# Late query units, query weights, first loads, paired norms and bf16 caches of a decoder step

**Profile.** The page is one execution under the profiler, slowest core; times in us unless marked ns, Lnnn a source line. Parts: engine busy times, 40 slices in busy tenths (PEclk is TensorE's granted clock), DMA queues, the critical chain, the costliest instruction groups (busy, mean ns, idle before and its releaser), DMA issues.

```text
span 3240.5 us, 55753 instructions; the slowest of 8 cores (3213.7 to 3240.5 us)
## 1 busy us (share of the span) xinstructions
PE 2880.1 (89%) x19524; PEld 1607.1 (50%) x19524; DVE 1358.6 (42%) x2485; ACT 1186.0 (37%) x1953; POOL 486.5 (15%) x654
## 2 busy tenths in 40 slices
PE   3999999899969999997789999979776787999997
PEld 1444665344434446663234466634455754444664
DVE  0123424566553234245211352477545656313426
ACT  1121322656553215124432152130556965322313
POOL 0011100011121111003310000056210033000000
PEclk9999999999979999999899999989888998999998
DMA  7667776355448777665544435453438866444661
GB/s 129 130 108 129 131 126 102 53 79 79 79 87 140 124 132 132 115 105 173 158 94 88 75 62 84 74 118 90 117 100 183 200 95 98 72 72 79 126 116 54
DMA packets 211133, 348.74 MB, mean 108 GB/s; under 512 B 78304, under 2 KB 143232, under 8 KB 210608
## 3 DMA queue, kind: packets, MB, share of 16 engines
q0 software_dynamic: 84304, 236.75, 44.2%
q1 hardware_dynamic: 126560, 108.44, 11.9%
HBM read 530.76 MB, written 51.10 MB: 180 GB/s over the span
## 4 chain that ended last, share of the span: by engine, by line
PE 72%; DMA 8%; DVE 7%; issue 6%; ACT 5%; SPq 2%; POOL 1%; DVEq 0%; ACTq 0%; POOLq 0%
PE psF L950 19%; PE psF L955 18%; PE psF L982 17%; DMA kscr<-k_st 3%; PE psF L2483 2%; PE psF L1004 2%; PE psF L1577 2%; DVE q_s L2560 2%; PE psF L1505 1%; DMA x<-xin 1%; DMA qscr<-q_st 1%; PE psF L1396 1%; DMA f_wup<-w_up 1%; PE psF L2851 1%; PE psF L2824 1%
## 5 line engine op out<-in xcount | busy, mean ns | idle before, releaser
L950 PE MATMUL psF<-f_h,f_wup 128*128 128x512 bf16 (+2 forms) x3520 | 699.2, 341 | 30.4 <-DMA f_wup<-w_up 13.5
L955 PE MATMUL psF<-f_h,f_wup 128*128 128x512 bf16 (+2 forms) x3520 | 693.9, 340 | 10.4 <-DVE f_g L1165 10.4
L1165 DVE TENSOR_TENSOR f_g<-psF,f_sa 128x512 bf16<-128x512 f32 (+2 forms) x440 | 258.8, 588 | 915.2 <-PE psF L955 868.9
L982 PE MATMUL psF<-f_g,f_wdn 128*128 128x512 bf16 (+2 forms) x2992 | 540.9, 343 | 7.7 <-DVE f_g L1165 7.7
L1099 ACT ACTIVATE f_sa<-psF 128x512 f32<-128x512 f32 (+2 forms) x440 | 226.3, 515 | 843.4 <-PE psF L950 826.6
L950 PEld LDWEIGHTS psF<-f_h,f_wup 128*128 128x128 bf16 x3520 | 340.3, 98 | 305.2 <-issue 49.0
L955 PEld LDWEIGHTS psF<-f_h,f_wup 128*128 128x128 bf16 x3520 | 346.3, 98 | 287.3 <-issue 21.7
L982 PEld LDWEIGHTS psF<-f_g,f_wdn 128*128 128x128 bf16 x2992 | 291.1, 98 | 250.9 <-issue 10.6
L665 DVE SCALAR_TENSOR_TENSOR x<-psF,mods,x 128x512 f32<-128x512 f32 (+2 forms) x160 | 103.0, 644 | 377.0 <-PE psF L982 343.7
L641 ACT ACTIVATE f_zq<-x 128x512 f32<-128x512 f32 (+2 forms) x140 | 76.9, 549 | 444.3 <-DVE x L665 370.9
L872 POOL DMA_DIRECT2D f_wup<-w_up x176 | 94.0, 535 | 822.9 <-PE psF L955 776.6
(11 more groups left out here) (305 smaller groups left out, 3371.4 us busy)
## 6 DMA issues: line engine op xcount, KB each, us to landing
f_wup<-w_up POOLq DMA_DIRECT2D x176, 512.0 KB, 6.8
f_wdn<-w_dn POOLq DMA_DIRECT2D x64, 704.0 KB, 7.6
ada_w<-w_ada POOLq DMA_DIRECT2D x64, 512.0 KB, 7.1
qscr<-q_st SPq DMA_DIRECT2D x96, 128.0 KB
x<-xin SPq DMA_DIRECT2D x4, 2048.0 KB, 29.6
g_w<-w_in_v POOLq DMA_DIRECT2D x8, 1024.0 KB, 12.1
g_w<-w_in_r POOLq DMA_DIRECT2D x8, 1024.0 KB, 11.4
g_w<-w_outa POOLq DMA_DIRECT2D x8, 1024.0 KB, 10.8
```

What stands on the lines that cost most here:

```text
L950: m = e.matmul(pa, lhsT=wt[:, 0, k, :], rhs=f_h[:, k, lo - h0:lo - h0 + n], start=(k == 0), stop=(k == KC - 1))
L955: m = e.matmul(pu, lhsT=wt[:, 1, k, :], rhs=f_h[:, k, lo - h0:lo - h0 + n], start=(k == 0), stop=(k == KC - 1))
L982: m = e.matmul(Y, lhsT=f_wdn[w % 2][:, kk, :], rhs=f_g[:, kk, lo - h0:lo - h0 + n], start=(kk == 0), stop=(kk == NJ - 1))
L1165: e.tensor_tensor(out=f_g[:, j, lo - h0:lo - h0 + n], in0=bank(2 + u % 2, n), in1=f_sa[u % 2][:, 0:n], op=ALU.mult).then_inc(v_g, 1)
```

**Timings so far.**

| | before |
|---|---|
| median of 3 executions | 3249.12 us (3245.63 to 3600.63) |
| profiled execution, slowest core's span | 3243.22 us, span 3240.5 us |
| TensorE busy | 2880.1 us (89%) |
| VectorE, ScalarE, GpSimd busy | 1358.6, 1186.0, 486.5 us |
| software DMA queue (GpSimd) | 236.75 MB, 44.2% of 16 engines |
| hardware DMA queue | 108.44 MB, 11.9% |
| third feed-forward layer | to about 2110 us |
| query projection ahead of attention | 2112 to 2266 us |
| attention | 2270 to 2606 us |
| output projection with sample attention | 2606 to 2748 us |

**Reference program.**

```python
def swiglu(h, w_up, w_down):
    a, u = jnp.split(h @ w_up, 2, axis=-1)
    return (jax.nn.silu(a) * u) @ w_down

def dilated_mixer(h, positions, k_ctx, v_ctx, w_q, w_out, is_prompt):
    B, T, _ = h.shape
    q = rope((h @ w_q).reshape(B, T, N_GROUPS * DIL_HEADS, DIL_HD), positions)
    q = q.reshape(B, T, N_GROUPS, DIL_HEADS, DIL_HD)
    outs, lses = [], []
    for g in range(N_GROUPS):
        dil = DIL_DILATIONS[g]              # 1, 4, 16
        steps = DIL_WINDOWS[g] // dil       # 128 in all three
        if is_prompt:
            o, lse = dilated_group_prompt(q[:, :, g], k_ctx, v_ctx, dil, steps)
        else:
            o, lse = dilated_group_sample(q[:, :, g], k_ctx, v_ctx, dil, steps, k_ctx.shape[1] - T)
        outs.append(o)
        lses.append(lse)
    w = jax.nn.softmax(jnp.stack(lses), axis=0)
    o = jnp.einsum('gbth,gbthe->bthe', w, jnp.stack(outs))
    return o.astype(h.dtype).reshape(B, T, DIL_HEADS * DIL_HD) @ w_out
```

**Change tried.**

1. The twelve late query units begin two sets later (QOFF), with four matmuls in each of four sets in place of 4, 3, 3, 3, 3; VectorE multiplies them at the same sets as before.
2. Of the eight query weight loads only four are issued at once, the others behind query units 2, 4, 8 and 10.
3. The first key, value and query loads of attention are issued by ScalarE's queue in place of SyncE's. The key loads for passes 8 and 9 (the first two of the second half) are issued at steps 25 and 29, before at 27 and 31.
4. From step 32 on, two steps share one Ln, one Exp and one multiply over 1024 columns; the accumulators then rotate over four banks.
5. The used part of both caches is cast to bf16 in DRAM by 32 DMAs on GpSimd's queue during the third feed-forward layer (two times 16 of its up-weight iterations). The sample attention's tiles are then loaded from there by SyncE; before, GpSimd's queue loaded and cast them from float32. The output weight's load comes 30 sets later.

```diff
 QSPAN = 7
-QCUT = (0, 4, 7, 10, 13, 16)
+QCUT = (0, 4, 8, 12, 16)
+QOFF = 2
...
+    cbk = nc.dram_tensor("cbk", [4, 4, 128, 1792], BF16, kind="Internal").ap()
+    cbv = nc.dram_tensor("cbv", [4, 4, 128, 1792], BF16, kind="Internal").ap()
...
                 pool_ada(e, f, hi, j)
+                if f == 2 and j >= 4 and j < 20:
+                    pool_precast(e, 16 * hi + j - 4)
...
-            e.dma_start(out=q_wp[c // 2][:, c % 2], in_=w_q_d[c]).then_inc(d_wonce[c], 16)
+            if c < 4:
+                e.dma_start(out=q_wp[c // 2][:, c % 2], in_=w_q_d[c]).then_inc(d_wonce[c], 16)
         for p in range(NQ1):
             pool_q_pair(e, p)
+            if p in (2, 4, 8, 10):
+                c = 4 + (2, 4, 8, 10).index(p)
+                e.dma_start(out=q_wp[c // 2][:, c % 2], in_=w_q_d[c]).then_inc(d_wonce[c], 16)
...
         for p in range(NQ1):
-            if p == NQ0 + 8:
-                sp_att_first(e)
             sp_q_store(e, p)
...
-        i, pos = divmod(n, QSPAN)
+        if n < QOFF:
+            return
+        i, pos = divmod(n - QOFF, QSPAN)
         p = NQ1 + i
         if p >= NQP or pos + 1 >= len(QCUT):
             return
...
+    def acc_bank(st):
+        return 4 + st % 2 if st < 32 else 4 + 2 * (st // 2 % 2) + st % 2
...
-        for i in range(4):
-            e.wait_ge(d_qst[i], 16 * 24)
-        pool_smp_load(e, 0)
-        e.wait_ge(p_vv, NSET // 2)
-        e.dma_start(out=o_w, in_=w_ob_d).then_inc(d_cstbwob, 16)
-        e.wait_ge(p_s, NSC)
-        pool_smp_load(e, 1)
-        pool_smp_load(e, 3)
-        e.wait_ge(p_vv, NSET)
-        pool_smp_load(e, 2)
+        e.wait_ge(d_ccw, 16 + 512)
+        e.wait_ge(p_vv, NSET // 2 + 30)
+        e.dma_start(out=o_w, in_=w_ob_d).then_inc(d_ccw, 16)
...
+    def pool_precast(e, i):
+
+        s, q = divmod(i // 2, 4)
+        src, dst = ((cache_k, cbk), (cache_v, cbv))[i % 2]
+        e.dma_start(out=dst[s, q], in_=src[s, q, :, 0:1792]).then_inc(d_ccw, 16)
...
+    def sp_smp_load(e, j):
+
+        s, q = divmod(j, 4)
+        e.dma_start(out=c_kt[j % NCB], in_=split_last(cbk[s, q], 2, 896)).then_inc(d_ck[j % NCB], 16)
+        e.dma_start(out=c_v[j % NCB], in_=split_last(cbv[s, q], 7, 256)).then_inc(d_ck[j % NCB], 16)
+
+    def sp_smp(e):
+
+        e.wait_ge(p_s, NSC)
+        sp_smp_load(e, 1)
+        e.wait_ge(p_vv, NSET)
+        sp_smp_load(e, 2)
+        e.wait_ge(v_nm, NSTEP)
+        sp_smp_load(e, 3)
+        for j in range(4, 16):
+            e.wait_ge(p_co, 2 * (j - 3))
+            sp_smp_load(e, j)
...
-            if st % 4 == 3 and pi + 2 < 16:
-                if pi + 2 == 8:
-                    e.wait_ge(p_qp, 1 + NQ1 + 6)
-                sp_kload(e, pi + 2)
+            if st % 4 == 3 and pi + 2 < 16 and pi + 2 not in (8, 9):
+                dma_kload(e, pi + 2)
+            elif st in (25, 29):
+                e.wait_ge(p_qp, 1 + NQ1 + 6)
+                dma_kload(e, pi + 2)
...
+            if st == 50:
+                e.wait_ge(d_ccw, 16 + 512)
+                sp_smp_load(e, 0)
...
     def act_att_n(e, st):
 
+        if st >= 32 and st % 2 == 0:
+            return
         num, den = heads(st)
-        nf = t_nf[num]
+        b = acc_bank(st)
+        nf, dn = (t_nf[num], psF[den, b, :]) if st < 32 else (t_nf2[num], psF[den, b - 1:b + 1, :])
         e.wait_ge(p_vv, 3 * st + 3)
         if st >= 1:
-            e.wait_ge(v_nm, st)
-        e.activation(out=nf, in_=psF[den, 4 + st % 2, :], func=AF.Ln).then_inc(a_nl, 1)
-        e.wait_ge(a_nl, 2 * st + 1)
+            e.wait_ge(v_nm, st if st < 32 else st - 1)
+        e.activation(out=nf, in_=dn, func=AF.Ln).then_inc(a_nl, 1)
+        e.wait_ge(a_nl, nl_no(st) - 1)
         e.activation(out=nf, in_=nf, func=AF.Exp, scale=-1.0).then_inc(a_nl, 1)
```

More of the change, by code:

```diff
@@ L251, in build_program @@
     w_ob_d = din("w_ob_d", [128, KC, 1024])
-    cache_k = din("cache_k_d", [4, KC, 128, 2048])
-    cache_v = din("cache_v_d", [4, 4, 128, 16, 256])
+    cache_k = din("cache_k_d", [4, 4, 128, 4096])
+    cache_v = din("cache_v_d", [4, 4, 128, 4096])
     w_in_qk = din("w_in_qk", [128, KC, 1024])
@@ L317, in build_program @@
     d_const = sem("d_const")
-    d_cstbwob = sem("d_cstbwob")
+    d_ccw = sem("d_ccw")
     d_wada = [sem("d_wada0"), sem("d_wada1")]
@@ L540, in build_program @@
     q_cs1 = at("q_cs1", 84480, [128, 2, 1040], F32)
+    oT23 = at("oT23", 16640, [128, 2, KC, 512], BF16)
     oT = {0: at("oT0", 0, [128, KC, 512], BF16), 512: at("oT1", 8192, [128, KC, 512], BF16),
-          T: at("oTs", 16384, [128, KC, 16], BF16),
-          1024: at("oT2", 16640, [128, KC, 512], BF16), 1536: at("oT3", 24832, [128, KC, 512], BF16)}
+          T: at("oTs", 16384, [128, KC, 16], BF16), 1024: oT23[:, 0], 1536: oT23[:, 1]}
     t_P16 = [at("t_P16%d" % i, 33280 + i * 2048, [128, 16, 64], BF16) for i in range(2)]
@@ L552, in build_program @@
     t_msk = at("t_msk", 131712, [128, 1664], BF16)
+    t_nf2 = at("t_nf2", 125568, [128, 2, 512], F32)
     t_kb = [at("t_kb%d" % i, 45568 + i * 4096, [128, T], BF16) for i in range(2)]
@@ L887, in pool_ffn @@
                 if f == 0 and hi == 0 and j == 2:
-                    e.dma_start(out=cstb, in_=cstb_d).then_inc(d_cstbwob, 16)
+                    e.dma_start(out=cstb, in_=cstb_d).then_inc(d_ccw, 16)
                 pool_ada(e, f, hi, j)
+                if f == 2 and j >= 4 and j < 20:
+                    pool_precast(e, 16 * hi + j - 4)
             for c in range(KC):
@@ L968, in pe_ffn @@
             if f == 0 and hi == 0:
-                e.wait_ge(d_cstbwob, 16)
+                e.wait_ge(d_ccw, 16)
             if (f, hi) == (3, 1):
@@ L2662, in pool_smp, with dma_kload, dma_vload @@
         e.tensor_tensor(out=mk(c_pg[u % 2], [c_pg[u % 2].ap[0], (4, 16), (1, 4)]), in0=tmp, in1=grp[2], op=ALU.add).then_inc(g_cg, 1)
-    def sp_kload(e, pi):
+    def dma_kload(e, pi):
         src = kscr[pi % 8]
         e.dma_start(out=t_k(pi), in_=src[:, 0:1024] if pi < 8 else src).then_inc(d_kt[pi % 2], 16)
-    def sp_vload(e, pi, part):
+    def dma_vload(e, pi, part):
         vt = t_v(pi)
@@ L2686, in sp_vload, with dma_qload @@
             e.dma_start(out=vt[:, i0:i0 + n2, :], in_=src).then_inc(d_vpm[pi % 2], 16)
-    def sp_qload(e, st):
+    def sp_smp_load(e, j):
[12 more added lines that the diff above has]
+            sp_smp_load(e, j)
+    def dma_qload(e, st):
         c, w, hh = att_step(st)
@@ L2691, in sp_qload, with dma_qload16 @@
         e.dma_start(out=mk(dst, [dst.ap[0], (1, 1024)]), in_=qscr[w, c, hh * 64:hh * 64 + 64, 0:1024]).then_inc(d_qz[st % 4], 16)
-    def sp_qload16(e, hs, b, s_):
+    def dma_qload16(e, hs, b, s_):
         half, c, hh = hs // 16, hs % 16 // 2, hs % 2
@@ L2698, in sp_qload16 @@
         e.dma_start(out=split_last(dst, 2, 256), in_=src).then_inc(s_, 16)
[L2700 to L2718, removed]
     def sp_att(e):
@@ L2722, in sp_att @@
             e.wait_ge(p_s, b + 1)
-            sp_qload16(e, 2, b, d_qz[2 + b])
+            dma_qload16(e, 2, b, d_qz[2 + b])
         for st in range(NSTEP):
@@ L2731, in sp_att @@
             if nx < NSTEP:
-                sp_qload(e, nx)
+                dma_qload(e, nx)
             if nx < 62:
-                sp_qload16(e, nx // 2 + 1, nx % 2, d_qz[nx % 4])
-            if st % 4 == 3 and pi + 2 < 16:
-                if pi + 2 == 8:
-                    e.wait_ge(p_qp, 1 + NQ1 + 6)
-                sp_kload(e, pi + 2)
+                dma_qload16(e, nx // 2 + 1, nx % 2, d_qz[nx % 4])
+            if st % 4 == 3 and pi + 2 < 16 and pi + 2 not in (8, 9):
[3 more added lines that the diff above has]
+                dma_kload(e, pi + 2)
             elif st % 4 == 0 and pi + 1 < 16:
@@ L2745, in sp_att @@
                     e.wait_ge(g_qo, 2 * NQP)
-                sp_vload(e, pi + 1, 0)
-            elif st % 4 == 1 and pi + 1 < 16:
-                sp_vload(e, pi + 1, 1)
+                dma_vload(e, pi + 1, 0)
+            if st % 4 == 1 and pi + 1 < 16:
+                dma_vload(e, pi + 1, 1)
             for p in range(NQ1, NQP):
@@ L2835, in pe_att_v @@
             e.wait_ge(v_qt2, NQ1 - 1)
-        if j == 0 and st >= 2:
+        if j == 0 and 2 <= st < 34:
             e.wait_ge(v_nm, st - 1)
-        acc = psF[:, 4 + st % 2, :]
+        elif j == 0 and st == 34:
+            e.wait_ge(v_qt1, NQP)
+            e.wait_ge(v_qt2, NQP)
+        elif j == 0 and st >= 36:
+            e.wait_ge(v_nm, 2 * (st // 2) - 2)
+        acc = psF[:, acc_bank(st), :]
         V = t_v(pi)
@@ L2852, in pe_att_v, with act_att_first @@
         m.then_inc(p_vv, 1)
+    def act_att_first(e):
+        e.wait_ge(a_xn, xn_no(3, T, KC - 1) + 1)
+        e.wait_ge(v_qt1, NQ0)
+        e.wait_ge(v_qt2, NQ0)
+        e.wait_ge(p_qsw, 1)
+        dma_kload(e, 0)
+        dma_kload(e, 1)
+        for part in range(2):
+            dma_vload(e, 0, part)
+        e.wait_ge(p_qp, 1 + NQ0 + 6)
+        for i in range(4):
+            e.wait_ge(d_qst[i], 16 * 12)
```

(48 more changed lines are left out.)

**Outcome.** Run time went down by 1.4%.

The changed kernel is 1.4% faster: ratio of the times 0.9861, 95% interval 0.9824 to 0.9899, which on 3249 us is about 45 us. The changed kernel's executions took 3202 to 3213 us. The profiled one took 3207.24 us, with a span of 3205.4 us, 35.1 us under that of before.

The account below looks back on a forecast made before the run. The prediction took TensorE to bound the kernel, busy for only 500 of 640 us from query to output stage. Gains of 80 us on its waits, less 4 us for the casts, gave 3173 us, range 3145 to 3205.

Parts of the forecast that it names:

- key wait: TensorE's 16.0 us wait for keys in attention, to shrink by 12 us with the second key load issued earlier.
- bad case: Third feed-forward layer: casts starve up weights, two to three us at each of 32 loads, 80 us, leaving 3255 us.

**Why the prediction was right about the late units and wrong about the total.**

The forecast was 3173 us, 76 under the kernel before, in a range of 3145 to 3205, and most likely (0.68) faster by over 2%. The measured ratio of 0.9861 is 1.4%, about 45 us, and the executions took 3202 to 3213 us, with a median of 3206.0. The direction was right, the size was not: the time lies at the far end of the range, just outside it by this median.

- **Main cause of the gain: the late query units.** The forecast took 40 us from waits of 3 to 4.5 us and a slow start at each of twelve units. With these units alone moved two sets later the first half of attention fell from 190.3 to 151.6 us and the kernel took 0.9878 of the time before; all five parts together give 0.9861. The mechanism was right: in the changed kernel TensorE's wait for the rotary multiplies in that half is 4.9 us where it was 42.8, and the half's granted clock 0.92 where it was 0.84. The total is as close as it is partly by luck. Two sets of slack were counted at 1.2 us each, but a set takes 1.56 us there (150 us for 96 sets), and the wait of a unit fell by 3.2 us, about two such sets, while some units still start at the lower clock (four matmuls in 1.86 us).
- **The step that failed: paired norms (one Ln, one Exp and one multiply for two steps), counted as a gain of 6 us.** ScalarE was named as the limit of the second half and a fixed cost was taken off it; what the longer instructions do to the engines beside it was put at nothing. The cost did come off: ScalarE's busy time fell from 124.9 to 118.0 us. The Trainium skill, "VectorE: DVE Perf Modes", section "The TRN2 errata — SBUF-src ops pay a fixed extra latency per instruction", says that a ScalarE instruction has a fixed cost beside its columns. The traces agree: an Ln of 512 columns takes 593 ns and one of 1024 takes 1019, an Exp 630 and 1055, so a pair saves 167 and 205 ns. But ScalarE then did over 2 us of norms in a row and VectorE 1.2 us ahead of a mask, while TensorE has two score slots; TensorE waited for a slot or a mask and at times went on at the lower clock (granted 0.89 in the mean of the half, 0.96 with single norms), and ScalarE idled 32 us waiting for scores, 16 before, nearly all of those behind the key load. Outside waits for loads the half takes 152.8 us with pairs and 131.2 with single norms; over the whole kernel single norms give 0.9848 of the time before, which by itself is not told apart from 0.9861. With the pairs alone added to the kernel before, the time was 1.0065 of it. Counted as 6 us gained, the pairs lose 14 to 18 us (154.9 against 141.1 in the changed kernel, 164.5 against 146.2 in the kernel before). With Ln, Exp and multiply of a pair spread over four sets in place of two, 8.5 us came back, so the lumps are shown as a cause; what makes the other part, 11.1 us over single norms outside load waits, is open.
- **The key wait, counted as a gain of 12 us.** Waits for loads in the second half of attention fell from 15.1 to 2.1 us, which looks right, but most of it is the slower sets: with single norms 9.9 us come back, on value and query loads. With nothing changed but the late units they are 11.5 us, so 1.6 us are left for the earlier key loads and the cache load moved away, which is within the spread between cores (6.5 to 12.4 us with single norms). The forecast did not name the transfer beside the wait, the 2 MB output weight load, cast on the way. With single norms and this load issued 45 sets later, the waits for loads stayed at 9.7 us and came as much later.
- **Paced weights (four of the eight query weight loads held back), counted as 12 us, are worth 7.** With all eight loads at once the query stage took 160.8 us, paced 153.8, and TensorE waited 19.6 us there for the rotary multiplies, paced 13.1. On the profiled core GpSimd waited for a store once there, for 17.5 us, and now waits four times, 22.9 us in all: the waits are cut up rather than removed, and the buffers between GpSimd and TensorE absorb only a part of each (TensorE waits 11.6 us in four waits where it waited 14.0 in one). The size was wrong.
- **First loads of attention by ScalarE's queue, counted as 3 us, show no gain.** The first wait of attention was 3.9 us for a query load and is 5.6 us for a memset on GpSimd (4.2 and 4.8 in the mean of the cores), which stands behind GpSimd's adds for the query stores. With ScalarE's loads but unpaced weights the query stage is 160.8 us, as before with 160.6. The Trainium skill, "DMA: Bandwidth & Descriptors", section "Issuing engines are not separate DMA queues", says that issuing on several engines saves only issue time. The traces agree, with those 160.8 and 160.6 us.
- **bf16 caches, counted as 7 us in the output stage, gave nothing there**: it takes 140.0 us before and 140.2 after. The cache loads of values fell from 10.2 to 4.6 us from issue to landing, and the DMA share from 0.74 to 0.35, but the waits of the sample scores were on ScalarE and stayed, 11.4 and 10.9 us. The step read a wait for ScalarE as if a transfer stood behind it; the waits that name a cache load came to 1.2 us.
- **Casts in the feed-forward layer, counted as a cost of 4 us**: the layer went from 488.7 to 492.5 us in the changed kernel, but takes 488.8 to 489.9 in the four variants of it with the same casts. The cost is between 0 and 4 us; the feared starving of the up weights did not come, with the DMA share of that layer at 0.73 to 0.78. (The forecast's bad case, 80 us of starving against 80 of gains, adds up to 3249 us and not to the 3255 given.)

By stage, in the mean of eight cores, 6.8 us came from the query stage (forecast 15), 41.3 from the first half (40), 8.7 were lost in the second (forecast a gain of 18), the output gave nothing (7), and the feed-forward layer lost 3.8 (4): the second half holds most of the miss. The sum is 35.6 us, within the 33 to 57 us of the ratio's interval, so some 10 of the 45 us have no stage.

**What to carry to other kernels.**

An instruction merged to save a fixed cost is a lump in its engine's queue: compare its length with the slack of the engine that feeds it (here two score slots) before counting the saving. When one stretch gets slower, waits for loads in it vanish from the profile without being cured; look at them again once it is fast. And before a step of a few us is judged, read the stage's borders on every core, not on the one that was slowest.

**What the runs showed of the hardware.**

- Right after a 2 MB load with a cast was issued on GpSimd's queue, one issue on SyncE's queue lasted 13.54 us, where the same issue mostly takes 0.45 to 0.60 us, and a value load issued 0.7 us ahead of it held TensorE for 11.3 us. With the load issued 45 sets later the wait came later too. On every core of three kernels the long wait ended 17 to 24 us after the issue of that load.
- A wait of TensorE as short as 0.94 us among sets was followed by matmuls at 1.2 GHz (five in 1.06 us, else 0.60); it had waited 1.40 us shortly before. Over the second half of attention the mean granted clock was 0.96 with single norms, 0.89 with pairs.
- 32 casts from DRAM to DRAM beside the up-weight loads raised the DMA share of the feed-forward layer's two stretches from 0.42 and 0.46 to 0.73 and 0.78, and cost 4 us at most.
